# First layer of the key and value compression: matmuls with split operands, blocks as the stationary side

## The chip, the cores and the metric

One core of one Trainium2 chip runs the program. The metric is the time of one execution on the device in microseconds (us); the median of the runs is compared. TensorE is called PE here, VectorE DVE, ScalarE ACT, GpSimd POOL, and SyncE SP.

## The reference, cut to what matters

The kernel computes two transformer blocks for 512 tokens. The change is in the second, in the part that compresses keys and values: 31 overlapping blocks of 32 tokens for each of 2 heads are flattened, and go through a layer of 2048 by 256, a gelu and a layer of 256 by 64.

```
def compress_blocks(k, pe, w1, w2):
    B, G, S, dh = k.shape
    ratio = CMP_BLOCK // CMP_STRIDE
    chunks = k.reshape(B, G, S // CMP_STRIDE, CMP_STRIDE, dh)
    n_cmp = S // CMP_STRIDE - ratio + 1
    blocks = jnp.concatenate([chunks[:, :, j:j + n_cmp] for j in range(ratio)], axis=3)
    flat = (blocks + pe).reshape(B, G, n_cmp, CMP_BLOCK * dh)
    return jax.nn.gelu(flat @ w1) @ w2
...
    k_cmp = rope(compress_blocks(kc, pe_k, ck_w1, ck_w2), pos_c)
    v_cmp = compress_blocks(vc, pe_v, cv_w1, cv_w2)
```

`w1` is `cmp_k_w1_2` or `cmp_v_w1_2`. The sum over 2048 is 16 sums over 128 partitions: partitions 0 to 63 hold a token's 64 channels in the first half of a block, partitions 64 to 127 those of the second half, and j (0 to 15) is the token within the half.

## The kernel before

Each engine has one instruction stream, written out by hand, and the streams wait for each other through semaphores (`wait_ge`, `then_inc`). There is no scheduler: the order in the code is the order on the engine.

**Split operands.** Most products are taken in three matmuls. An f32 tile is split into a high part, rounded to the type fp32r by a copy on ACT (`high`, L1505), and a low part, the rest, by a subtraction on DVE (`low`, L1926); `three` (L853) then sums high by high, high by low and low by high. The weights come in units of 128 x 1024 (U2+0, U2+1, ... in the second block), through a ring of 5 raw places and 4 high places; the low part is written over the raw one. A unit's place is given free again when PE has used it, and the next transfer, the next `high` and the next `low` follow from that. Other matmuls, the transposes and the compression among them, take plain f32 operands.

**Order in the second block.** PE makes the projections kv2, kwvg and q2 (four units each, U2+0 to U2+11), then four times a group of 8 transposes (L1130) and a pool projection of 24 matmuls (units U2+12 to U2+15), then the compression's first layer (L1141), then the 16 transposes of the queries (L1151), then the gate projections ga 0 to 3 (from unit U2+16 on), the second layer (L1161, L1166), and so on.

**The first layer before.** For keys (m = 0), then values (m = 1), for each half c of the 256 hidden units and each j, one f32 matmul takes 128 x 128 of the weight as the stationary operand and the 62 blocks of both heads as the moving one. That is 64 matmuls, which the program issues as 128. The 62 columns of one j lie 16 elements apart in `blk`. ACT takes each result with the gelu (`take`, kinds hidk L1439 and hidv L1444), and its first gelu loads the function's table.

**Who feeds it.** SP brings the two weights in 16 pieces of 128 x 512 (L749), two behind each unit of u = U2+9 to U2+16, into the space of the gates gb (keys) and ga (values). DVE writes the blocks out of the transposed rows and adds the position table (L2184, four instructions for each of keys and values), with `low` of units between. It then makes the low parts of the transposed keys `kT` (L2194), turns the queries (`rope`, six instructions, L2154 to L2159; the second `rope_done`) and makes the low parts of U2+16 to U2+19. PE's transposes of the queries wait for that `rope_done`. ACT takes the pool projections (L1436) and makes `kT_hi` (L1660) between. POOL meanwhile forms the pool means, from the first taken pool projection on (L2550 to L2557); ACT reads them at L1689.

**Results in the other direction.** `AT` numbers the tiles of PE's two result banks 0 and 1; the list `A2` sets their order. A tile needs that of two before it to be taken (`a_free`), so ga 0 needs hidk's gelu and ga 1 needs hidv's.

## Time and profile before

| | us |
|---|---|
| median of 3 runs | 1046.78 |
| the runs | 1046.75 to 1049.96 |
| the profiled execution | 1047.31 |
| its span on the core | 1045.5 |
| PE busy | 1034.8 |
| DVE busy | 641.1 |
| ACT busy | 522.2 |
| POOL busy | 346.7 |

The span goes from the first to the last instruction; the time of the execution holds a little more. Matmuls overlap in the records: one of 512 columns lasts 0.39 us, and the next one starts 0.23 us after it. How fast PE goes is read from the starts, not from the durations.

### The profile page before, as it was taken

The page shows a single profiled execution, that of the slowest core. Times are in us where ns is not written, and L with a number is a line of the kernel's source. Part 1 is how long each engine was busy: PE and PEld are TensorE (multiplying, and loading weights), DVE is VectorE, ACT ScalarE, POOL GpSimd, SP SyncE. Part 2 cuts the span into 40 slices and gives each one's busy share as a digit, 9 for nine tenths or more (in the row PEclk, how much of TensorE's full clock was granted, in tenths as well). Part 3 has the DMA queues.
Part 4 walks back from the last instruction along what each step waited for, and adds up shares of the span by engine and source line. Part 5 has one row for each costly group of instructions (what it writes and reads, how often), then busy time and mean ns, then how long its engine had stood idle before and what let it go on. Part 6 is the DMA issues. An engine that isn't in the chain of part 4 may idle for free. (4 is left out here: it accounts for less than half of the span.)

```text
span 1045.5 us, 14416 instructions
## 1 busy us (share of the span) xinstructions
PE 1034.8 (99%) x5362; PEld 849.0 (81%) x5362; DVE 641.1 (61%) x1129; ACT 522.2 (50%) x945; POOL 346.7 (33%) x334
## 2 busy tenths in 40 slices
PE   9999999999999999999999999999999999999997
PEld 7788888888878898988787788888888888888885
DVE  5578998666765233514567888344322325999976
ACT  7454345455662333434567874224443446554554
POOL 0022110004330003700264520008779945753542
PEclk9999999999999999999999999999999999999999
DMA  9654322223320384133200461249999942443542
GB/s 331 117 113 118 101 81 71 71 59 124 133 91 1 109 262 141 41 81 81 61 1 2 125 223 55 81 132 326 352 355 339 329 139 61 151 135 137 201 181 82
DMA packets 99639, 146.26 MB, mean 140 GB/s; under 512 B 6209, under 2 KB 60225, under 8 KB 99569
## 3 DMA queue, kind: packets, MB, share of 16 engines
q1 hardware_dynamic: 86016, 129.70, 38.2%
q10 hardware_dynamic: 12768, 12.88, 3.9%
q0 software_dynamic: 784, 2.75, 1.7%
q8 instruction: 43, 0.70, 0.3%
q14 instruction: 28, 0.22, 0.1%
HBM read 123.69 MB, written 21.63 MB: 139 GB/s over the span
## 5 line engine op out<-in xcount | busy, mean ns | idle before, releaser
L2371 DVE TENSOR_TENSOR w_lo<-wring,w_hi 128x1024 fp32r<-128x1024 f32 x32 | 49.0, 1530 | 112.4 <-ACT w_hi L1780 112.4
L1926 DVE TENSOR_TENSOR u_lo<-wring,u_hi 128x1024 fp32r<-128x1024 f32 (+1 forms) x64 | 79.4, 1249 | 53.1 <-ACT u_hi L1505 52.5
L853 PE MATMUL bank<-u_hi,h_hi 128*128 128x512 f32 (+1 forms) x288 | 110.9, 385 | 0.1
L853 PE MATMUL bank<-u_hi,h_lo 128*128 128x512 f32 (+1 forms) x288 | 109.1, 379 | 0.0
L853 PE MATMUL bank<-u_lo,h_hi 128*128 128x512 f32 (+1 forms) x288 | 109.0, 378 | 0.0
L1505 ACT ACTIVATE u_hi<-wring 128x1024 fp32r<-128x1024 f32 (+1 forms) x64 | 65.8, 1032 | 82.7 <-PE bank L853 70.6
L853 PE MATMUL bank<-h_hi,w_lo 128*128 128x512 f32 (+2 forms) x272 | 104.5, 384 | 0.0
L853 PE MATMUL bank<-h_hi,w_hi 128*128 128x512 f32 (+2 forms) x272 | 104.4, 384 | 0.0
L853 PE MATMUL bank<-h_lo,w_hi 128*128 128x512 f32 (+2 forms) x272 | 104.3, 384 | 0.0
L853 PE MATMUL bank<-h_hi,u_hi 128*128 128x512 f32 x224 | 94.1, 420 | 0.3 <-ACT arena L1447 0.2
L1339 PE MATMUL bank<-s_hi,f_hi 128*128 128x512 f32 x224 | 88.5, 395 | 0.1
L1340 PE MATMUL bank<-s_hi,f_lo 128*128 128x512 f32 x224 | 88.5, 395 | 0.0
L1341 PE MATMUL bank<-s_lo,f_hi 128*128 128x512 f32 x224 | 88.2, 394 | 0.0
L853 PE MATMUL bank<-h_hi,u_lo 128*128 128x512 f32 x224 | 87.9, 392 | 0.0
L853 PE MATMUL bank<-h_lo,u_hi 128*128 128x512 f32 x224 | 87.5, 391 | 0.0
L1780 ACT ACTIVATE w_hi<-wring 128x1024 fp32r<-128x1024 f32 x32 | 33.9, 1059 | 95.4 <-PE bank L853 95.4
L2397 DVE TENSOR_TENSOR s_lo<-wring,s_hi 128x2048 fp32r<-128x2048 f32 (+1 forms) x32 | 67.2, 2098 | 13.8 <-ACT s_hi L1810 13.8
L2573 POOL TENSOR_SCALAR arena<-arena,stats 128x128 f32<-128x128 f32 (+3 forms) x64 | 40.7, 647 | 103.6 <-DVE stats L2327 103.5
L1810 ACT ACTIVATE s_hi<-wring 128x2048 fp32r<-128x2048 f32 (+1 forms) x32 | 54.4, 1699 | 25.9 <-PE bank L1341 25.8
L853 PEld LDWEIGHTS bank<-u_hi,h_hi 128*128 128x128 f32 x288 | 54.1, 188 | 11.4 <-issue 1.3
L853 PEld LDWEIGHTS bank<-u_lo,h_hi 128*128 128x128 f32 x288 | 54.1, 188 | 10.2
L853 PEld LDWEIGHTS bank<-u_hi,h_lo 128*128 128x128 f32 x288 | 54.1, 188 | 9.5
(351 smaller groups left out, 2459.4 us busy)
## 6 DMA issues: line engine op xcount, KB each, us to landing
wring<-in_w_in SPq DMA_DIRECT2D x60, 512.0 KB, 3.9
wring<-in_w_ff ACTq DMA_DIRECT2D x12, 1024.0 KB, 8.4
wring<-sums_kept SPq DMA_DIRECT2D x16, 768.0 KB, 4.2
wring<-in_w_ff SPq DMA_DIRECT2D x22, 512.0 KB, 6.1
wring<-in_w_ff SPq DMA_DIRECT2D x32, 256.0 KB, 3.3
sums_kept<-wring SPq DMA_DIRECT2D x22, 256.0 KB, 5.6
arena<-in_w_out SPq DMA_DIRECT2D x4, 1024.0 KB, 5.1
wring<-in_w_out SPq DMA_DIRECT2D x2, 2048.0 KB, 13.0
```

The lines of the kernel that those rows point to most:

```text
L853: last = mm(b, lhs, rhs, start=(start and n == 0), stop=(stop and n == 2))
L1339: mm(b, f[0][:, token], w[0][:, high], start=start, stop=False)
L1340: mm(b, f[1][:, token], w[0][:, high], start=False, stop=False)
L1341: return mm(b, f[0][:, token], w[1][:, lows], start=False, stop=stop)
L1505: run(u_hi[u % HI_UNITS][:, 0:unit_cols(u)], raw_unit(u), ACT.Copy).then_inc(u_hi_done, 1)
L1780: run(dst, src, ACT.Copy).then_inc(w_hi_done, 1)
L1810: run(s_hi[m % 4][:, 0:PAIR - at], pair_raw(m)[:, at:PAIR], ACT.Copy).then_inc(s_hi_done, 1)
L1926: v.tensor_tensor(u_lo[u % RAW_UNITS][:, 0:cols], raw_unit(u), u_hi[u % HI_UNITS][:, 0:cols].bitcast(F32), ALU.subtract).then_inc(u_lo_don ...
L2371: v.tensor_tensor(cut(w_lo[ring3(m)]), src, cut(w_hi[ring3(m)]).bitcast(F32), ALU.subtract).then_inc(w_lo_done, 1)
L2397: v.tensor_tensor(s_lo[pair_place(m)][:, at:PAIR], pair_raw(m)[:, at:PAIR], s_hi[m % 4][:, 0:PAIR - at].bitcast(F32), ALU.subtract)
L2573: g.tensor_scalar(place, place, den2[:, u:u + 1], gates[:, i, at:at + 1], ALU.mult, ALU.mult).then_inc(scaled, 1)
```

## The change

The first layer gets split operands, and the sides of the product are exchanged. The blocks' high and low parts stand side by side, 62 + 62 columns for each j (`blk_pair`), and are the stationary operand; the weight's high part, then its low part, 256 columns wide, are the moving one. Each of the 32 matmuls for keys and the 32 for values writes 124 rows of 256: rows 0 to 61 from the blocks' high parts, rows 62 to 123 from the low parts, with both parts of the weight summed. ACT copies that result (kinds rawk and rawv) into `hid_sum`. Then `add_halves` multiplies it by `fold`, two unit matrices one above the other, in plain f32, which adds the two halves and turns the result back to hidden units by blocks: two matmuls of 62 columns for keys, two for values. Those for keys stand ahead of the queries' transposes, those for values behind.

```
+            n62 = G2 * NC
+            for m, name in enumerate(("rawk", "rawv")):
+                pe.wait_ge(kc_lo_done, (8, 11)[m])
+                b = a_bank((name, 0))
+                for j in range(16):
+                    w_high = ckv_hi[m][j // 4][:, 256 * (j % 4):256 * (j % 4 + 1)]
+                    w_low = ckv_lo[m][:, 256 * j:256 * (j + 1)]
+                    for n, weight in enumerate((w_high, w_low)):
+                        last = mm(b[0:2 * n62, 0:256], blk_pair[m][:, 2 * n62 * j:2 * n62 * (j + 1)], weight,
+                                  start=(j == 0 and n == 0), stop=(j == 15 and n == 1))
+                last.then_inc(a_full, 1)
+
+            def add_halves(m):
                 b = a_bank((("hidk", "hidv")[m], 0))
                 for c in range(2):
-                    for j in range(16):
-                        last = mm(b[:, 64 * c:64 * c + G2 * NC], ckv[name][:, j, c * P:(c + 1) * P],
-                                  blk[m][:, :, :, j].rearrange("p g c -> p (g c)"), start=(j == 0), stop=(j == 15))
+                    last = mm(b[:, 64 * c:64 * c + n62], hid_sum[m][:, c * P:(c + 1) * P], fold[0:2 * n62, :], start=True, stop=True)
                 last.then_inc(a_full, 1)
 
+            add_halves(0)
             pe.wait_ge(rope_done, 2)
...
+            add_halves(1)
             for e in range(4):
                 t_unit("ga", e)
```

On ACT the high parts are added, four copies of 128 x 1024 for each weight and one of 128 x 992 for each set of blocks, the copies of the results, and a table load right behind the first of these (`A2` gets rawk and rawv ahead of hidk and hidv):

```
+                elif kind in ("rawk", "rawv"):
+                    m = ("rawk", "rawv").index(kind)
+                    act.wait_ge(rope_done, 2)
+                    last = run(hid_sum[m], b[0:2 * G2 * NC, 0:256], ACT.Copy)
...
+            def hidden_high(m):
+                act.wait_ge(ckv_in[m], 16 * 8)
+                for c in range(4):
+                    run(ckv_hi[m][c], ckv_raw[m][:, 1024 * c:1024 * (c + 1)], ACT.Copy).then_inc(kc_hi_done, 1)
+
+            def block_high(m):
+                act.wait_ge(t_free, TT[("kv", m, G2 - 1)] + 1)
+                if m == 0:
+                    act.wait_ge(t_full, TT[("kv", 1, G2 - 1)] + 1)
+                else:
+                    act.wait_ge(kc_lo_done, 8)
+                run(blk_part(m, 0), blk_flat[m], ACT.Copy).then_inc(kc_hi_done, 1)
...
+                        if (kind, k) == ("q2", 0):
+                            act.wait_ge(x_out, 16 * NT)
+                            hidden_high(0)
...
+                if m == 2:
+                    act.wait_ge(kc_lo_done, 10)
...
+                if tile == ("pool", 0):
+                    hidden_high(1)
+                if tile in (("pool", 1), ("pool", 2)):
+                    block_high(i - 1)
...
+                if kind == "rawk":
+                    nc.scalar.preload_act_table(ACT.Gelu_apprx_tanh)
```

On DVE the low parts are added, each a subtraction of the same size, and `fold`:

```
+            v.tensor_tensor(fold, ident[:, 0:G2 * NC], ident[:, G2 * NC:2 * G2 * NC], ALU.add).then_inc(kc_lo_done, 1)
+            for c in range(4):
+                hidden_low(0, c)
             for m in range(2):
...
                 low(U2 + 13 + m)
+                if m == 0:
+                    hidden_low(1, 0)
+                    hidden_low(1, 1)
+                else:
+                    block_low(0)
+                    hidden_low(1, 2)
+            low(U2 + 15)
             for m in range(4):
                 if m == 2:
-                    low(U2 + 15)
+                    block_low(1)
+                    hidden_low(1, 3)
```

SP issues the same 16 pieces, those of the values four at a time, behind two units where four had two each:

```
-                        if U2 + 9 <= u < U2 + 17:
-                            for piece in range(2 * (u - U2 - 9), 2 * (u - U2 - 9) + 2):
+                        if U2 + 9 <= u < U2 + 15:
+                            for piece in range(*{9: (0, 2), 10: (2, 4), 11: (4, 6), 12: (6, 8), 13: (8, 12), 14: (12, 16)}[u - U2]):
```

The blocks are written as before, with j innermost; the copy and the subtraction read them with j outermost (`blk_flat`, 16 elements from one read to the next) and write `blk_pair` in the order in which PE reads it. The rest of the change is places in memory: among others `ck_hi` in `x`, whose copy to memory (`x_out`) has to be out first, the pair for keys in the space of `dup` 0 and 1, and `hid_sum` in `junk`, where DVE's `rope` keeps its intermediate products.

How the streams stand, PE first, from the last pool projection to ga 0, before (the f32 matmuls of 62 columns are the first layer, those from `consts` the queries' transposes):

```order
L853 MATMUL bank<-h_lo,u_hi_79 128x512
L853 MATMUL bank<-h_hi,u_lo_73 128x512
L1141 MATMUL bank<-arena 128x62 x64
L1151 MATMUL bank<-consts,arena 128x128 x16
L853 MATMUL bank<-h_hi,u_hi_76 128x512
L853 MATMUL bank<-h_lo,u_hi_76 128x512
L853 MATMUL bank<-h_hi,u_lo_74 128x512
```

and now (32 rows each read `ck_hi` or `ck_lo`, and `cv_hi` or `cv_lo`; `junk` is `hid_sum`):

```order
L864 MATMUL bank<-h_hi,u_lo_80 128x512
L1155 MATMUL bank<-ck_hi,blk_pair_65 124x256
L1155 MATMUL bank<-ck_lo,blk_pair_65 124x256
...
L1155 MATMUL bank<-cv_hi_61,blk_pair_66 124x256
L1155 MATMUL bank<-cv_lo,blk_pair_66 124x256
...
L1162 MATMUL bank<-arena,junk 128x62 x2
L1172 MATMUL bank<-consts,arena 128x128 x16
L1162 MATMUL bank<-arena,junk 128x62 x2
L864 MATMUL bank<-h_hi,u_hi_83 128x512
```

In place of 64 f32 matmuls stand 64 of 256 columns, and two and two of `add_halves` around the transposes.

DVE from the last `low` ahead of the blocks (L2184) to the start of `rope` (L2154), before:

```order
L1926 TENSOR_TENSOR u_lo_75<-wring,u_hi_76 128x1024
L2184 TENSOR_TENSOR arena<-bank,small 64x496 x4
L1926 TENSOR_TENSOR u_lo_71<-wring,u_hi_77 128x1024
L2184 TENSOR_TENSOR arena<-bank,small 64x496 x4
L1926 TENSOR_TENSOR u_lo_72<-wring,u_hi_78 128x1024
L2194 TENSOR_TENSOR kT_lo<-bank,kT_hi 128x512 x2
L1926 TENSOR_TENSOR u_lo_73<-wring,u_hi_79 128x1024
L2194 TENSOR_TENSOR kT_lo<-bank,kT_hi 128x512 x2
L2154 TENSOR_TENSOR junk<-arena,consts 128x256
```

and now (L1976 is `low`, L2247 the blocks, L2265 `kT_lo`):

```order
L1976 TENSOR_TENSOR u_lo_82<-wring,u_hi_83 128x1024
L2235 TENSOR_TENSOR arena<-consts 128x62
L2229 TENSOR_TENSOR ck_lo<-arena,ck_hi 128x1024 x4
L2247 TENSOR_TENSOR arena<-bank,small 64x496 x4
L1976 TENSOR_TENSOR u_lo_78<-wring,u_hi_84 128x1024
L2229 TENSOR_TENSOR cv_lo<-arena,cv_hi_61 128x1024 x2
L2247 TENSOR_TENSOR arena<-bank,small 64x496 x4
L1976 TENSOR_TENSOR u_lo_79<-wring,u_hi_85 128x1024
L2233 TENSOR_TENSOR blk_pair_65<-arena,blk_pair_65 128x16x62
L2229 TENSOR_TENSOR cv_lo<-arena,cv_hi_62 128x1024
L1976 TENSOR_TENSOR u_lo_80<-wring,u_hi_86 128x1024
L2265 TENSOR_TENSOR kT_lo<-bank,kT_hi 128x512 x2
```

One addition for `fold`, eight subtractions for the weights and two for the blocks have come in (the last two, for the second set of blocks and the values' last quarter, stand right behind these rows and ahead of the last two `kT_lo`); the last unit's `low` has moved ahead of `kT_lo`.

ACT from the second pair of `kT_hi` to `q2T_hi`, before:

```order
L1660 ACTIVATE kT_hi<-bank 128x512 x2
L1436 ACTIVATE arena<-bank 128x512
L1505 ACTIVATE u_hi_79<-wring 128x1024
L1439 ACT_TABLE_LOAD
L1439 ACTIVATE arena<-bank 128x2x31 x2
L1444 ACTIVATE arena<-bank 128x4x31 x4
L1665 ACTIVATE q2T_hi<-bank 128x512 x4
```

and now (L1458 takes the last pool projection, L1531 is `high`):

```order
L1704 ACTIVATE kT_hi<-bank 128x512 x2
L1458 ACTIVATE arena<-bank 128x512
L1531 ACTIVATE u_hi_86<-wring 128x1024
L1462 ACTIVATE junk<-bank 124x256
L1744 ACT_TABLE_LOAD
L1462 ACTIVATE junk<-bank 124x256
L1465 ACTIVATE arena<-bank 128x2x31 x2
L1470 ACTIVATE arena<-bank 128x4x31 x4
L1709 ACTIVATE q2T_hi<-bank 128x512 x4
```

The table load now stands between the copies of the two results, and the gelus follow both.

## Rows read from the trace of the kernel before

**Rows 1.** The page's first part and its TensorE clock, in 40 slices.

```profile
PE 1034.8 (99%) x5362; PEld 849.0 (81%) x5362; DVE 641.1 (61%) x1129; ACT 522.2 (50%) x945; POOL 346.7 (33%) x334
...
PEclk9999999999999999999999999999999999999999
```

**Rows 2.** Timeline of PE about the first layer: start us, us, what, count.

```profile
424.93 14.43 PE L1141 MATMUL bank<-arena 128*128 128x62 f32 x128
439.18 1.93 PE L1151 MATMUL bank<-consts,arena 128*128 128x128 f32 x16
440.86 0.47 PE L853 MATMUL bank<-h_hi,u_hi 128*128 128x512 f32 x1
```

**Rows 3.** Timeline of PE: kwvg's 280 columns, from first to behind last; 256 columns.

```profile
365.28 0.29 PE L853 MATMUL bank<-u_hi,h_hi 128*128 128x280 f32 x1
...
377.74 0.40 PE L853 MATMUL bank<-u_hi,h_hi 128*128 128x512 f32 x1
...
560.77 0.28 PE L1242 MATMUL bank<-pt_lo,v_both 128*128 128x256 f32 x1
560.89 0.28 PE L1242 MATMUL bank<-pt_hi,v_both 128*128 128x256 f32 x1
561.01 0.28 PE L1242 MATMUL bank<-pt_lo,v_both 128*128 128x256 f32 x1
```

**Rows 4.** PE weight loads by line: ns least/median/most, first and last start.

```profile
L1141 PEld LDWEIGHTS bank<-arena x128: 188/192/192, 424.7 to 439.0; 128*128 128x128 f32 x128
...
L1242 PEld LDWEIGHTS bank<-pt_hi,v_both x80: 187/188/193, 521.4 to 612.3; 128*128 128x128 f32 x80
```

**Rows 5.** Timeline of DVE, 400 to 433 us; in brackets the idle time before.

```profile
400.15 2.79 DVE L2184 TENSOR_TENSOR arena<-bank,small 64x496 f32<-64x496 f32 x4 [14.38 <-PE bank L1130]
402.97 1.23 DVE L1926 TENSOR_TENSOR u_lo<-wring,u_hi 128x1024 fp32r<-128x1024 f32 x1
406.50 2.79 DVE L2184 TENSOR_TENSOR arena<-bank,small 64x496 f32<-64x496 f32 x4 [2.30 <-PE bank L1130]
...
414.98 1.29 DVE L2194 TENSOR_TENSOR kT_lo<-bank,kT_hi 128x512 fp32r<-128x512 f32 x2 [4.43 <-ACT kT_hi L1660]
...
421.32 1.29 DVE L2194 TENSOR_TENSOR kT_lo<-bank,kT_hi 128x512 fp32r<-128x512 f32 x2 [3.80 <-ACT kT_hi L1660]
422.53 0.91 DVE L2154 TENSOR_TENSOR junk<-arena,consts 128x256 f32<-128x256 f32 x1
...
425.25 1.51 DVE L2159 TENSOR_TENSOR arena<-junk 128x256 f32<-128x256 f32 x1
426.68 6.30 DVE L1926 TENSOR_TENSOR u_lo<-wring,u_hi 128x1024 fp32r<-128x1024 f32 x4
```

**Rows 6.** Timeline of ACT, 388 to 469 us.

```profile
388.89 1.06 ACT L1505 ACTIVATE u_hi<-wring 128x1024 fp32r<-128x1024 f32 x1 [4.38 <-PE bank L853]
...
406.06 0.60 ACT L1436 ACTIVATE arena<-bank 128x512 f32<-128x512 f32 x1 [4.80 <-PE bank L853]
...
412.42 0.60 ACT L1436 ACTIVATE arena<-bank 128x512 f32<-128x512 f32 x1 [4.82 <-PE bank L853]
...
432.29 1.28 ACT L1439 ACT_TABLE_LOAD   x1 [5.62 <-PE bank L1141]
433.59 0.34 ACT L1439 ACTIVATE arena<-bank 128x62 f32<-128x62 f32 x2
...
466.42 2.18 ACT L1689 ACTIVATE uT_hi<-arena 128x512 fp32r<-128x512 f32 x4
```

**Rows 7.** SP's last pieces of the keys' weight; issues by line, median us to landing.

```profile
378.35 1.05 SPq L749 DMA_DIRECT2D arena<-in_cmp_k_w  x2
...
arena<-in_cmp_k_w SPq DMA_DIRECT2D x8, 256.0 KB, 4.8
```

**Rows 8.** Timeline of POOL, towards the end of the pool means.

```profile
426.76 2.03 POOL L2551 TENSOR_TENSOR arena<-arena 128x511 f32<-128x511 f32 x1
...
437.39 1.27 POOL L2557 TENSOR_TENSOR arena<-arena 128x512 f32<-128x512 f32 x1
```

More of the change, by code:

```diff
@@ L216, in build @@
     A2 += [("pool", g) for g in range(4)]
-    A2 += [("hidk", 0), ("hidv", 0)]
+    A2 += [("rawk", 0), ("rawv", 0), ("hidk", 0), ("hidv", 0)]
     A2 += [("ga", e) for e in range(4)]
@@ L327, in build @@
         blk_at = used[0]
-        blk = {m: region(G2 * NC * 16).rearrange("p (g c j) -> p g c j", g=G2, c=NC) for m in range(2)}
+        blk_raw = [region(2 * G2 * NC * 16)[:, 0:G2 * NC * 16], arena[:, kT2_at + 2 * S:kT2_at + 2 * S + G2 * NC * 16]]
+        blk = [a.rearrange("p (g c j) -> p g c j", g=G2, c=NC) for a in blk_raw]
         hidk_at = used[0]
@@ L331, in build @@
         hidv = region(2 * G2 * 4 * NCP).rearrange("p (m g r c) -> p m g r c", m=2, g=G2, r=4)
+        fold = region(G2 * NC, used[0])
         kcn = region(G2 * 2 * HD).rearrange("p (g r d) -> p g r d", g=G2, r=2)
@@ L336, in build @@
         pmT = uT
+        attn_at = used[0]
         attnT = region(NT * 512).rearrange("p (c s) -> p c s", c=NT)
-        ckv = {"ck": gbT.rearrange("p e s -> p (e s)").rearrange("p (k n) -> p k n", n=256),
-               "cv": gaT.rearrange("p e s -> p (e s)").rearrange("p (k n) -> p k n", n=256)}
+        ckv_raw = [a.rearrange("p e s -> p (e s)") for a in (gbT, gaT)]
         ccw = region(2 * 2 * HD).rearrange("p (m k d) -> p m k d", m=2, k=2)
@@ L375, in build @@
         gb_at = ga_at + KC * S
+        ck_hi = half("ck_hi", 4096, ("x", 0))
+        cv_hi = [half("cv_hi0", 2048, ("arena", attn_at)), half("cv_hi1", 2048, ("arena", q2T_at))]
+        ckv_hi = [[ck_hi[:, 1024 * c:1024 * (c + 1)] for c in range(4)],
+                  [cv_hi[c // 2][:, 1024 * (c % 2):1024 * (c % 2 + 1)] for c in range(4)]]
+        ckv_lo = [half("ck_lo", 4096, ("arena", gb_at)), half("cv_lo", 4096, ("arena", ga_at))]
+        BLK = G2 * NC * 16
+        blk_pair = [half(f"blk_pair{m}", 2 * BLK, ("arena", (NT * 512, blk_at)[m]))[:, :] for m in range(2)]
+        blk_part = lambda m, part: blk_pair[m].rearrange("p (j h n) -> p h j n", j=16, h=2)[:, part, :, :]
+        blk_flat = [a.rearrange("p (n j) -> p j n", j=16) for a in blk_raw]
+        hid_sum = [junk[0:2 * G2 * NC, 512 + 256 * m:768 + 256 * m] for m in range(2)]
         uT_hi = half("uT_hi", 4 * S, ("arena", gb_at + 2 * S))
@@ L1135, in _ @@
             pe.wait_ge(t_free, TT[("kv", 1, G2 - 1)] + 1)
-            for m, name in enumerate(("ck", "cv")):
-                pe.wait_ge(ckv_in[m], 16 * 8)
+            n62 = G2 * NC
[10 more added lines that the diff above has]
+            def add_halves(m):
                 b = a_bank((("hidk", "hidv")[m], 0))
                 for c in range(2):
-                    for j in range(16):
-                        last = mm(b[:, 64 * c:64 * c + G2 * NC], ckv[name][:, j, c * P:(c + 1) * P],
-                                  blk[m][:, :, :, j].rearrange("p g c -> p (g c)"), start=(j == 0), stop=(j == 15))
+                    last = mm(b[:, 64 * c:64 * c + n62], hid_sum[m][:, c * P:(c + 1) * P], fold[0:2 * n62, :], start=True, stop=True)
                 last.then_inc(a_full, 1)
+            add_halves(0)
             pe.wait_ge(rope_done, 2)
@@ L1183, in _ @@
             pe.wait_ge(t_free, TT[("q2", 1)] + 1)
-            pe.wait_ge(kc_lo_done, 1)
+            pe.wait_ge(kc_lo_done, 12)
             for i in range(NT):
@@ L2174, in _, with hidden_low, block_low @@
                 low(U2 + u)
+            def hidden_low(m, c):
+                dve.wait_ge(kc_hi_done, 4 * m + c + 1)
+                cut = slice(1024 * c, 1024 * (c + 1))
+                v.tensor_tensor(ckv_lo[m][:, cut], ckv_raw[m][:, cut], ckv_hi[m][c].bitcast(F32), ALU.subtract).then_inc(kc_lo_done, 1)
+            def block_low(m):
+                dve.wait_ge(kc_hi_done, 9 + m)
+                v.tensor_tensor(blk_part(m, 1), blk_flat[m], blk_part(m, 0).bitcast(F32), ALU.subtract).then_inc(kc_lo_done, 1)
+            v.tensor_tensor(fold, ident[:, 0:G2 * NC], ident[:, G2 * NC:2 * G2 * NC], ALU.add).then_inc(kc_lo_done, 1)
+            for c in range(4):
+                hidden_low(0, c)
             for m in range(2):
@@ L2234, in _ @@
             last.then_inc(t_free, 1)
-            dve.wait_ge(kc_hi_done, 1)
+            dve.wait_ge(kc_hi_done, 11)
             v.tensor_tensor(kcT_lo[:, :], kcT.rearrange("p g r c -> p (g r c)"), kcT_hi[:, :].bitcast(F32), ALU.subtract).then_inc(kc_lo_done, 1)
```

5 lines of the change are left out of this document (2 added, 3 removed).

## Prediction

> **What bounds the kernel now.** I read the page's first part before anything else: PE is busy for 1034.8 of 1045.5 us, and its granted clock is at full speed, 2.4 GHz, in all 40 slices [rows 1]. DVE and ACT are busy for 61% and 50%. So the time is the length of PE's own stream, and a change counts by what it takes out of that stream, unless a feeder falls so far behind that PE must wait. Next the timeline of PE about the first layer [rows 2]. The layer's 128 issues start at 424.93 and the queries' transposes at 439.18: 14.25 us without a gap, 0.111 us for each issue. The transposes take until 440.86, when ga 0 starts. The last view is the timelines of DVE and ACT from 388 us on [rows 5, 6]: both are idle several times here, and what ends an idle time is nearly always PE. They are led by PE, and have room.
>
> **What leaves PE's stream.** The 64 f32 matmuls, in 128 issues: 14.25 us [rows 2].
>
> **What comes in: 64 matmuls of 256 columns.** The nearest row is the value product of the later attention, also split operands, 256 moving columns: starts at 560.77, 560.89 and 561.01, so 0.12 us each [rows 3]. That is a short run. For a long one I take the kwvg projection: 4 units x 4 tiles x 2 x 3 = 96 matmuls of 280 columns in 377.74 - 365.28 = 12.46 us, 0.130 us each [rows 3]. With fewer columns the new ones can't well be slower than that, and I don't expect them below the 0.111 us of an f32 issue of 62 columns, which is the shortest spacing in [rows 2, 3] of anything that multiplies. So 64 x 0.12 = 7.68 us, with ends of 7.1 and 8.3 us. The stationary side has 124 columns in place of 128, for which I take nothing off.
>
> Here the rows and a rule differ. The rows show 0.12 us from start to start at 256 columns, at the granted clock of 2.4 GHz. The Trainium skill, "TensorE: Matmul & The Clock Gate", section "Back-to-back issue gap", gives columns over 2.4 plus 2.5 ns for a single gap, and says that pairs of weight load and matmul are spaced otherwise. By that gap alone 64 would take an estimated 7.0 us and the result would be 0.7 us lower. The trace decides, and the sum keeps 7.68.
>
> **The four matmuls of add_halves.** They are plain f32, 62 moving columns, like those that leave. 64 of those were 128 issues, so these are 8 issues: 8 x 0.111 = 0.89 us. From below they could cost half, if a single issue does for a matmul (0.45); from above, 1.5 us, if each pair also waits 0.3 us for its operand. I take 0.9.
>
> **The sum on PE.** -14.25 + 7.68 + 0.89 = -5.68, rounded to -5.6 us for two more borders between kinds of matmul. If nobody is late, everything behind comes 5.6 us sooner. The stages behind are led by PE too (PE is at 99% over the whole span), and the transfers there start on PE's releases, so I expect them to move along and give nothing back.
>
> **Is the first operand there?** The keys' weight lands last. Its last two pieces are issued from 378.35 on, until 379.4, and take 4.8 us: about 384.2 [rows 7]. On ACT `hidden_high(0)` stands ahead of the `high` that started at 388.89 after 4.38 us of idle time [rows 6]; ACT is free from 384.5. Four copies of 1.06 us at the most (price of that `high`) are 4.2 us: over at 388.8, and that `high` is not late. The four subtractions of DVE, 1.23 us each by the row at 402.97, and `fold` are 5.1 us; they fall into the 14.38 us of idle time that ended at 400.15 [rows 5]. The values' weight is on SP in 8 more issues behind two units, some 0.5 us each; the units' own transfers wait for PE between them, so nothing queues. ACT's `hidden_high(1)` needs 4.2 of the 4.80 us of idle time that ended at 406.06, `block_high(0)` lies in the 4.82 us up to 412.42, `block_high(1)` in the next such gap [rows 6]. For a block's copy the nearest row is again 1.06 us for 1024 contiguous elements; its 992 elements are read 16 apart, and for that I allow up to twice the price, 2.1 us. It still fits.
>
> **DVE's row of work up to the transposes of the queries.** This is the tightest place, since `rope` stands behind all of it and PE and now ACT's first result copy wait for `rope`. From 402.97 on come four subtractions of the values' weight (4 x 1.23 = 4.9) and two for the blocks (2 x 1.23 = 2.5): 7.4 us, or 9.8 with the blocks at twice the price. DVE's idle times before `rope` were 2.30 + 4.43 + 3.80 = 10.5 us [rows 5]. In order: two weights' quarters after the `low` at 402.97, over at 406.7 where DVE was wanted at 406.50; then `low`, a block and a quarter and a `low`, over at about 414.3, where ACT's `kT_hi` is awaited until 414.98; then a block and a quarter, over at 418.9, where `kT_hi` is awaited until 421.32. So `rope` starts at 422.5 as before and ends at 425.25 + 1.51 = 426.8. PE wants the keys' operands at 424.9 (there at 414, four counts earlier) and the values' at 424.9 + 3.8 = 428.8 (there at 419). It reaches the transposes at 424.93 + 7.68 + 0.45 = 433.1, so `rope` has 6.3 us in hand.
>
> **ACT behind it.** The keys' result is full at 428.8. Its copy of 256 columns is between the 0.34/2 us of the gelu's 62 columns and the 0.60 us of 512 [rows 6], say 0.4: 429.3. The table load of 1.28 us runs until 430.6, while PE multiplies for the values. The values' result is full at about 432.8, copied at 433.3; PE wants it behind the transposes, at 434.8. The keys' gelu ends at about 434.0, and ga 0, which needs it, is due at 435.3. With the table load behind it that gelu would be just in time. The waits that the change adds stand ahead of others: behind `kc_lo_done` in front of the third `kT_hi` stand the last pool projection's copy and a `high`; behind `rope_done` in front of the first result copy stand the table load, both gelus and `q2T_hi`. Both are met by 3 us or by 2.
>
> **POOL.** Its pool means end at 437.39 + 1.27 = 438.7 [rows 8] and ACT wants the last of them at about 466.4 - 5.6 = 460.8 [rows 6]: no matter.
>
> **Rivals.** (a) *The weight loads bind.* A weight load lasts 188 to 192 ns in every such row [rows 4]. If two in a row couldn't overlap here, 64 x 0.188 = 12.0 us come in, and -14.25 + 12.0 + 0.9 leaves -1.3: 1045.5. Against it: loads of the same length stand beside the spacings of 0.111 and 0.12 us. 4%.
> (b) *Slower: DVE is locked out by POOL.* The first of `rope`'s six instructions, a product of two tiles in SBUF while POOL adds, takes 0.91 us and the last 1.51, and a run of four `low` 6.30 us, 1.58 each, where one costs 1.23 [rows 5]. Some waiting is there already, about 0.4 us for each. A POOL addition lasts up to 2.03 us [rows 8]. If each DVE instruction with two SBUF operands from 408 us on waited for a whole one (4 new, 2 `low`, 6 of `rope`), that were 12 x 2.03 = 24.4, plus 4.9 of new work, less 4.43 + 3.80 of idle time: `rope` 21 us late, PE waiting 14.7 us, and 1041.2 + 14.7 = 1055.9. It decides from 6.3 us of lateness on, and makes the kernel slower from 6.3 + 5.6 = 11.9 us on. By the rows the lateness is 4 x 0.4 + 4.9 - 8.2, below zero. 2%.
> The Trainium skill, "SBUF — State Buffer", section "Who interferes with whom", states this lock: a DVE instruction with two SBUF inputs and a GpSimd one that reads SBUF block each other for whole instructions. By its letter the 1055.9 would be possible; the trace agrees that there is waiting and shows a fifth of it.
> (c) *The gain is given back later*, by a transfer or by DVE in the attention or the feed-forward stage that doesn't follow PE's releases. PE's 99% speaks against it; the busy time counts drains, though, and can cover short waits. If half or all of 5.6 us is lost, the time is 1044.0 to 1046.8. 5%.
> (d) *The change doesn't save on PE what it says*: an added border or a late result copy costs 1 to 2 us: 1042.2 to 1043.2. 7%.
>
> **How the numbers follow.** The sum is made against the profiled execution: 1047.31 - 5.6 = 1041.7. The median of the runs is 0.5 us under that execution, at 1046.78, so 1041.2 is my number. The forecast has 82%, the rivals 18%. The bounds of the costs, 7.1 to 8.3 and 0.45 to 1.5, give 1040.2 to 1042.4. Reaching over (d) and a little noise on the low side, the range is 1040.0 to 1043.2. 0.3%, about what a measurement of this kernel can tell from no change, is 3.1 us: faster by more needs a time under 1043.6. That holds for the forecast and (d), and a little of (c): 90%. Within: (a) and most of (c), 7%. Slower: (b) and what I have not seen, 3%.
>
> **What would show it.** PE's new line should have starts 0.12 us apart and cover 7.7 us; behind it two times 0.45 us, with no idle time ahead of either or of the transposes; ga 0 should start 5.6 us earlier against the start of the layer. DVE's `rope` should start within 1 us of where it did. Wrong would be spacings at 0.19 (a), idle time of PE ahead of the transposes behind DVE (b), or ga 0 early and the end not (c).

## The result and the profile after

The kernel after takes 1041.67 us in the median of six runs (1040.6 to 1042.39), the kernel before 1046.78 (1046.6 to 1049.96). The ratio is 0.9946, with a 95% interval of 0.9935 to 0.9957: 5.1 us less, where the prediction had 5.6. The profiled execution of after took 1042.39 us with a span of 1040.6. The page's first part and the clock of after, beside [rows 1]:

```profile
PE 1029.2 (99%) x5306; PEld 843.2 (81%) x5306; DVE 660.3 (63%) x1140; ACT 533.9 (51%) x957; POOL 350.7 (34%) x334
...
PEclk9999999999999999999999999999999999999999
```

PE is busy 5.6 us less, DVE 19.2 us and ACT 11.7 us more, and the clock row has its highest digit in all 40 slices. Timeline of PE about the first layer after (start us, us, what, count), beside [rows 2]; L1155 is the new layer, L1162 `add_halves`, L1172 the queries' transposes:

```profile
424.94 0.28 PE L1155 MATMUL bank<-ck_hi,blk_pair 128*124 128x256 f32 x1
425.06 0.28 PE L1155 MATMUL bank<-ck_lo,blk_pair 128*124 128x256 f32 x1
...
432.50 0.55 PE L1162 MATMUL bank<-arena,junk 124*128 124x62 f32 x4
432.89 1.92 PE L1172 MATMUL bank<-consts,arena 128*128 128x128 f32 x16
434.65 0.56 PE L1162 MATMUL bank<-arena,junk 124*128 124x62 f32 x4
435.01 0.47 PE L864 MATMUL bank<-h_hi,u_hi 128*128 128x512 f32 x1
```

No row has a bracket for idle time, and the starts follow each other evenly: PE waited for nothing here. The 64 matmuls take 432.50 - 424.94 = 7.56 us (0.118 each), the first pair of `add_halves` 0.39, the second 0.36. ga 0 starts at 435.01 in place of 440.86. The layer begins 0.01 us later than before, so this place gives 5.86 us. The PE weight loads of the new line (ns least/median/most):

```profile
L1155 PEld LDWEIGHTS bank<-ck_hi,blk_pair x16: 184/184/187, 424.7 to 428.4; 128*124 128x124 f32 x16
```

They are about as long as those in [rows 4], and yet there is one for every 0.118 us: they overlap, as the loads of the old layer did at a spacing of 0.111. Timeline of ACT after, beside [rows 6]:

```profile
407.51 1.95 ACT L1582 ACTIVATE blk_pair<-arena 128x992 fp32r<-128x992 f32 x1
...
428.93 0.38 ACT L1462 ACTIVATE junk<-bank 124x256 f32<-124x256 f32 x1 [2.24 <-PE bank L1155]
429.33 1.28 ACT L1744 ACT_TABLE_LOAD   x1
432.70 0.38 ACT L1462 ACTIVATE junk<-bank 124x256 f32<-124x256 f32 x1 [2.09 <-PE bank L1155]
433.15 0.34 ACT L1465 ACTIVATE arena<-bank 128x62 f32<-128x62 f32 x2
```

The keys' gelu is over at 433.5, 1.5 us ahead of ga 0. Timeline of DVE after, beside [rows 5] (L2233 the blocks' low parts, L2229 a quarter of the weight's, L2265 `kT_lo`, L2204 to L2209 `rope`):

```profile
410.47 2.92 DVE L2233 TENSOR_TENSOR blk_pair<-arena,blk_pair 128x992 fp32r<-128x992 f32 x1
...
417.74 1.90 DVE L2233 TENSOR_TENSOR blk_pair<-arena,blk_pair 128x992 fp32r<-128x992 f32 x1
419.56 1.57 DVE L2229 TENSOR_TENSOR cv_lo<-arena,cv_hi 128x1024 fp32r<-128x1024 f32 x1
421.33 1.29 DVE L2265 TENSOR_TENSOR kT_lo<-bank,kT_hi 128x512 fp32r<-128x512 f32 x2 [0.20 <-ACT kT_hi L1704]
422.54 1.26 DVE L2204 TENSOR_TENSOR junk<-arena,consts 128x256 f32<-128x256 f32 x1
...
426.75 0.44 DVE L2209 TENSOR_TENSOR arena<-junk 128x256 f32<-128x256 f32 x1
```

Of the 10.5 us that DVE was idle here, 0.20 is left, and `rope` still starts where it did. It ends at 426.75 + 0.44 = 427.19.

**Where some of it went.** Matched matmul by matmul, after runs 5.85 us ahead of before at ga 0, and 5.0 us ahead from 704.83 on. The PE row of after there, the last token tile of the first feed-forward layer:

```profile
704.83 0.33 PE L864 MATMUL bank<-h_hi,w_hi 128*128 128x128 f32 x1 [0.59 <-DVE h_lo L1999]
```

This wait has no counterpart before. PE waits for the last `h_lo` (the low part of the layer's input), which DVE makes while POOL starts its pair sums (additions of two halves of a weight). Two timelines of DVE, after and then before:

```profile
701.45 3.33 DVE L1999 TENSOR_TENSOR h_lo<-arena,h_hi 128x512 fp32r<-128x512 f32 x2
```

```profile
706.89 2.39 DVE L1949 TENSOR_TENSOR h_lo<-arena,h_hi 128x512 fp32r<-128x512 f32 x2
```

### The profile page after: what moved, and what is told of

Read it like the earlier page. It is cut to its first block and busy times, and to the rows that moved or that the text cites. A ratio compares the mean times of both kernels' runs of the same rounds, so it can differ in the third digit from the quotient of the medians.

```text
span 1040.6 us, 14333 instructions
## 1 busy us (share of the span) xinstructions
PE 1029.2 (99%) x5306; PEld 843.2 (81%) x5306; DVE 660.3 (63%) x1140; ACT 533.9 (51%) x957; POOL 350.7 (34%) x334
## 5 line engine op out<-in xcount | busy, mean ns | idle before, releaser
L2442 DVE TENSOR_TENSOR w_lo<-wring,w_hi 128x1024 fp32r<-128x1024 f32 x32 | 51.2, 1599 | 109.8 <-ACT w_hi L1830 109.8
L1976 DVE TENSOR_TENSOR u_lo<-wring,u_hi 128x1024 fp32r<-128x1024 f32 (+1 forms) x64 | 80.8, 1272 | 52.0 <-ACT u_hi L1531 51.4
L1531 ACT ACTIVATE u_hi<-wring 128x1024 fp32r<-128x1024 f32 (+1 forms) x64 | 65.8, 1032 | 79.7 <-PE bank L864 57.7
```

The source lines that it names most:

```text
L1531: run(u_hi[u % HI_UNITS][:, 0:unit_cols(u)], raw_unit(u), ACT.Copy).then_inc(u_hi_done, 1)
L1976: v.tensor_tensor(u_lo[u % RAW_UNITS][:, 0:cols], raw_unit(u), u_hi[u % HI_UNITS][:, 0:cols].bitcast(F32), ALU.subtract).then_inc(u_lo_don ...
L2442: v.tensor_tensor(cut(w_lo[ring3(m)]), src, cut(w_hi[ring3(m)]).bitcast(F32), ALU.subtract).then_inc(w_lo_done, 1)
```

## Does the late stage take part of the gain?

The rival (c) was that the gain is given back later. One theory: what the profiled execution of after lost at 704.83 is a matter of that execution, the moment at which POOL's first sum falls among the last `h_lo`. The other: it happens in most runs and explains why 5.1 us were timed where the layer gives 5.9. `e1_again` is the kernel after once more. `e2_hold` is after, and `e3_hold_before` is before, with POOL's pair sums held until the last `h_lo` is made:

```
+            pool.wait_ge(h_lo_done, halves("h3", NT - 1, 1) + 1)
             for j in range(NP):
                 pair_sums(j)
```

> The changed kernel once more, unchanged, beside the others of this call. Its six times so far lie in two groups, 1040.6 to 1041.1 and 1042.2 to 1042.4, and its profiled execution is of the upper one. Theory L (POOL and DVE shut each other out at the start of the feed-forward stage, as it happens to fall): two groups again, median between 1040.6 and 1042.4. Rival (chance of the first chip): one group, spread under 0.5 us. On PE both expect the first layer at 0.118 us a matmul, 7.6 us in all.

> The changed kernel, and POOL's first sum of two weight halves (pair_sums(0)) waits until DVE has made the last h_lo of the feed-forward input. Theory L: DVE's last two h_lo take 1.3 us in place of 3.3, PE's wait of 0.59 us ahead of the last token tile goes, the values fall into one group at 1040.6 to 1041.1. Rival R (the 0.8 us is lost for another reason, such as an input that comes late from memory): the wait on h_lo stays and the time stays near 1041.7. Rival S: POOL's sums start some 5 us later and something behind them is late, 1042 to 1046.

> The kernel before with the same wait of POOL. There DVE's last two h_lo took 2.39 us and PE showed no wait for them. Theory L: no gain, 1046.6 to 1047.0, since it was just in time. Rival R2 (PE did lose there as well, hidden in the overlap of the records): 0.3 to 0.8 us faster, about 1046.2.

| | us, median (range) | ratio to before, interval | span |
|---|---|---|---|
| e1_again | 1042.12 (1041.6 to 1044.17) | 0.9958, 0.9946 to 0.9971 | 1039.8 |
| e2_hold | 1041.94 (1040.58 to 1043.58) | 0.9953, 0.994 to 0.9967 | 1038.8 |
| e3_hold_before | 1046.83 (1046.47 to 1048.07) | 1.0, 0.9991 to 1.0008 | 1044.8 |

The kernel before, run beside them, has 1047.1. The expectations on the spread did not come true: the times of e1_again form no two groups and lie further apart than 0.5 us, and those of e2_hold did not gather at 1040.6 to 1041.1. Neither profiled execution shows the wait for `h_lo`. In e1_again the lead over before is 5.9 us at ga 0 (against the layer's start) and still that at the end. The hold makes the two last `h_lo` short; timeline of DVE in e2_hold:

```profile
700.56 1.29 DVE L1999 TENSOR_TENSOR h_lo<-arena,h_hi 128x512 fp32r<-128x512 f32 x2
```

So the mechanism is real, 3.33 us against 1.29. It is not confined to the one execution either. PE's wait for `h_lo` in two of the runs below (us in total, times, longest), e5_halves_behind, then e10_rows:

```profile
PE bank L864 <- DVE h_lo L1999: 0.3, 1, 0.3
```

```profile
PE bank L864 <- DVE h_lo L1999: 0.5, 1, 0.5
```

e11_wide and e12_no_low lose 0.2 us there; e4, e6, e7, e8 and e9 lose nothing, nor does e1_again. That is five traces of eleven without the hold, with 0.2 to 0.6 us. But the hold doesn't make either kernel measurably faster, the runs with it scatter as much as those without, and with it in both kernels the medians are 1046.83 - 1041.94 = 4.9 us apart, no more than without. So the second theory falls: the wait comes in some executions, and it does not explain why 5.1 us were timed. What is between 5.9 us in the layer and 5.0 to 5.2 us in the medians is not settled. The profiled executions differ by about as much in places that have nothing to do with the change: in the first 23 us, where the first transfers land, they stand 0.4 us ahead of before (e2_hold) to 0.2 us behind it (e1_again); a transfer after 610 us is another such place (below, e12_no_low).

## What makes the layer short: exchange, split, or both?

The prediction did not say what either would give alone. Theory X: each has a price of its own by rows and only both together pay. Theory Y: one of them carries the gain. `e6_split_only` has split operands but the old sides, 192 matmuls of 62 columns in three products per j, and no raw tiles or `add_halves`:

```
+                for c in range(2):
+                    for j in range(16):
...
+                        for n, (weight, part) in enumerate(((w_high, b_high), (w_high, b_low), (w_low, b_high))):
+                            last = mm(b[:, 64 * c:64 * c + n62], weight, part, start=(j == 0 and n == 0), stop=(j == 15 and n == 2))
```

`e7_exchange_only` has the new sides with plain f32 operands, 32 matmuls of 256 columns that the program issues as 64, and takes the preparation of high and low parts out:

```
+                for j in range(16):
+                    last = mm(b[0:n62, 0:256], blk[m][:, :, :, j].rearrange("p g c -> p (g c)"), ckv_raw[m][:, 256 * j:256 * (j + 1)],
+                              start=(j == 0), stop=(j == 15))
```

`e11_wide` keeps the old sides and takes the blocks' high and low parts together as 124 moving columns, 128 matmuls; the products with the low parts are computed but not added to the result:

```
+                            last = mm(b[:, 128 * c:128 * c + 2 * n62], weight, blk_pair[m][:, 2 * n62 * j:2 * n62 * (j + 1)],
```

> The changed kernel with split operands but without the exchange: the weight's 128 x 128 pieces are the stationary side, the blocks' 62 columns the moving one, three products each, 192 matmuls; no copies of a result, no add_halves. Theory X (a matmul costs its moving columns, but never less than about 0.11 us, so only the exchange makes split operands pay): 192 x 0.11 = 21 us for the layer, ga 0 21.1 + 1.7 us behind its start, kernel 12.7 us slower than the changed one, about 1054. Rival Y (the split alone brings the gain, since each f32 matmul is issued twice and an fp32r one once, and short ones follow closer): 192 x 0.06, about 11 us, 1044.

> The changed kernel with the exchange but without the split: 32 plain f32 matmuls, blocks (62 columns, 16 elements apart) stationary, weight of 256 columns moving; result copied and turned back by the same four small matmuls with a unit matrix. No high and low parts are made. Theory X: an f32 matmul goes out in two issues of 256 columns with twice the passes, 64 x 0.22 = 14 us, plus 0.8: 0.5 us slower than the kernel before, about 1047.3. Rival Z (the exchange alone brings the gain): 64 x 0.118 = 7.6 us as in the changed kernel, 1041.5.

> Split operands without the exchange, with the blocks' high and low parts side by side as 124 moving columns: 2 halves x 16 x 2 parts of the weight for each of keys and values, 128 matmuls; the products with the blocks' low parts are computed but left out of the result, and there is no raw tile and no add_halves. Theory X (the floor of 0.111 us for a weight load with its matmul holds here too, at full clock): 128 x 0.111 = 14.2 us, as long as the layer before, time 1046 to 1047.5. Theory Y (the clock falls to 1.2 GHz after some 5 us, as it did in the 62-column run of e6_split_only): about 5 us at 0.111 and the other 83 matmuls at 0.21, 22 us together, time about 1055, and the granted clock near 0.5 in the layer.

Timelines of PE, e7_exchange_only, then e11_wide (its last matmul of the layer and the transposes):

```profile
424.89 14.08 PE L1152 MATMUL bank<-arena 128*62 128x256 f32 x64
438.90 0.65 PE L1159 MATMUL bank<-consts,junk 62*128 62x62 f32 x4
```

```profile
425.44 0.22 PE L1156 MATMUL bank<-blk_pair,ck_hi 128*128 128x124 f32 x1
...
439.57 0.28 PE L1156 MATMUL bank<-blk_pair,cv_lo 128*128 128x124 f32 x1
439.68 1.94 PE L1172 MATMUL bank<-consts,arena 128*128 128x128 f32 x16
```

Stretches of e6_split_only (us, then busy us and count of each engine, granted clock of PE, DMA share, GB/s), and its PE timeline behind the layer:

```profile
core 0: us, PE busy (x) PEld busy (x) DVE busy (x) ACT busy (x) POOL busy (x), PEclk, DMA share, GB/s
425.00:430.00 5.00, 5.00 (x46) 4.96 (x44) 4.96 (x6) 1.54 (x2) 4.77 (x6) 1.00 0.38 105
430.00:440.00 10.00, 10.00 (x49) 10.00 (x49) 4.35 (x3) 0.00 (x0) 9.52 (x12) 0.50 0.00 0
...
461.61 3.21 PE L1173 MATMUL bank<-consts,arena 128*128 128x128 f32 x16
```

| kernel | operands | issues x columns | us each | layer, us | time, us |
|---|---|---|---|---|---|
| before | f32 | 128 x 62 | 0.111 | 14.25 | 1046.78 |
| e7_exchange_only | f32 | 64 x 256 | 0.219 | 14.0 | 1048.11 |
| e6_split_only | split | 192 x 62 | 0.111, then 0.21 | 36.4 | 1071.03 |
| e11_wide | split | 128 x 124 | 0.111 | 14.24 | 1048.06 |
| after | split | 64 x 256 | 0.118 | 7.56 | 1041.67 |

The three forms between the first and the last row were timed once each. The kernel before took 1047.48 us beside e6 and e7, and 1047.13 beside e11.

Theory X holds for the layer in e7 and e11, with one miss in e6. Three forms are at 0.111 us whether they move 62 or 124 columns, in f32 or split: up to there the columns cost nothing. What sets this least spacing was not varied; each issue has its own weight load, and the pair of the two is my guess. Exchange alone makes half as many issues of four times the columns, and an f32 issue of 256 columns costs 0.219 us. A split one costs 0.118, barely over the 0.111. So the gain is that 64 issues do what 128 did, each at nearly the least price; it needs the exchange for the width and the split for the price of the width.

Two times missed their expectations though the layer met them. e7_exchange_only was to take about 1047.3 and took 1048.11: its small matmuls with the transposes between them take 441.97 - 438.90 = 3.07 us up to ga 0, where after needs 2.51. e11_wide was to take 1046 to 1047.5 and took 1048.06: its ga 0 comes 15.93 us behind the layer's start, as before, and its layer started 0.5 us later than in the profiled execution of before.

The miss is e6_split_only. At 0.111 us its 192 matmuls would take 21.3 us. They started so, 44 of them from 425.22 to 430 us, and from 430 us on the granted clock was 0.50, that is 1.2 GHz, with 47 starts in 10 us, until behind the layer; even the transposes took 3.0 us (461.61 to 464.58) in place of 1.7. By the records PE was busy in all of that time and ahead of it. The kernel before, 128 issues of 62 columns in a row at the same spacing, kept 2.4 GHz, and so did e11_wide. What sets the three apart for the clock stays open: no run varied it alone, and e6_split_only ran once, so a chance of that execution isn't ruled out.

## How far does a shorter layer carry?

`e12_no_low` leaves out the 32 products with the weight's low part. The preparation on ACT and DVE is as in after, so PE alone gets faster:

```
-                    for n, weight in enumerate((w_high, w_low)):
...
+                    last = mm(b[0:2 * n62, 0:256], blk_pair[m][:, 2 * n62 * j:2 * n62 * (j + 1)], w_high,
+                              start=(j == 0), stop=(j == 15))
```

> The kernel after without the 32 products with the weight's low part; what the DVE and ACT prepare is as before. Theory X (PE's stream is the bound, nothing is late): 32 x 0.118 = 3.8 us less in the layer, but the queries' transposes then come due at 429.1, and the keys' raw copy waits for rope, which ends near 427.2: copy over at 427.7, first add_halves at 428.7 or so, just not late. ga 0 at about 431.3, the end 3.8 us earlier than after: 1037.4 to 1038.4. Theory Y (the margin is used up): PE idles 0.5 to 1.5 us ahead of the first add_halves, ga 0 at 432 to 433, time 1038.5 to 1040.

Timeline of PE in e12_no_low (L1161 is `add_halves` there):

```profile
424.97 2.06 PE L1154 MATMUL bank<-ck_hi,blk_pair 128*124 128x256 f32 x16
...
428.76 0.55 PE L1161 MATMUL bank<-arena,junk 124*128 124x62 f32 x4
...
431.27 0.47 PE L864 MATMUL bank<-h_hi,u_hi 128*128 128x512 f32 x1
...
616.80 0.50 PE L864 MATMUL bank<-pm_hi,br_hi 128*128 128x512 f32 x1 [0.92 <-DVE br_lo L1980]
```

Locally theory X is right to 0.02 us: the layer takes 428.76 - 424.97 = 3.79 us, ga 0 starts 3.77 us earlier against the layer's start than in after, and there is no idle time ahead of `add_halves`. The time is 1039.08, in the range of theory Y, but not by Y's mechanism: 0.92 us go at 616.80. What stands behind it is a weight piece of the branch product. First SP's issue of it and ACT's copy (which waits for it) in e12_no_low, then the same two in after:

```profile
609.46 0.51 SPq L692 DMA_DIRECT2D wring<-in_w_branch_pool  x1
...
614.42 1.06 ACT L1538 ACTIVATE br_hi<-wring 128x1024 fp32r<-128x1024 f32 x1 [2.40 <-DMA wring<-in_w_branch_pool]
```

```profile
613.18 0.51 SPq L692 DMA_DIRECT2D wring<-in_w_branch_pool  x1
...
617.32 1.06 ACT L1539 ACTIVATE br_hi<-wring 128x1024 fp32r<-128x1024 f32 x1 [1.57 <-DMA wring<-in_w_branch_pool]
```

The issue moved with PE, 3.7 us earlier. But from issue to copy it is 5.0 us here, 4.1 in after, 4.0 in before and 3.6 in e4_no_table; over all thirteen other traces it is 3.6 to 4.1. PE gets there as `br_lo` is finished in after and in before. So the loss comes from one transfer that landed late, and the stage has no reserve against such a landing. Whether it was chance, or whether the shorter layer brings it about, one execution doesn't show.

## The order around the transposes

`e4_no_table` takes the early table load out, `e5_halves_behind` puts the keys' `add_halves` behind the transposes, with the load kept:

```
-                if kind == "rawk":
-                    nc.scalar.preload_act_table(ACT.Gelu_apprx_tanh)
```

```
-            add_halves(0)
             pe.wait_ge(rope_done, 2)
...
+            add_halves(0)
             add_halves(1)
```

> The changed kernel without the early table load: it is then made at the first gelu, behind both copies of the results. Read from the timeline, not from the time. My sum: keys' halves full at 433.0, table until 434.4, gelu until about 435.05, ga 0 due at 435.01: PE waits between 0 and 0.2 us. Rival: the load is on the path in full, 1.3 us.

> The kernel after with the keys' add_halves moved behind the queries' transposes (both pairs then stand there, the early table load is kept). Theory X: ga 0 needs the tile before the last, the keys' gelu, to be taken. The keys' second add_halves matmul would end near 434.9, the gelu (0.34 us for its two instructions, about 0.7 us with the semaphores) near 435.5, and PE would show an idle time of 0.4 to 1.1 us ahead of ga 0; ga 0 starts at 435.4 to 436.1 in place of 435.0, the end is later by as much. Theory Y: the gelu is hidden behind the values' pair of add_halves and the matmul pipeline; ga 0 starts within 0.2 us of the kernel after.

ACT in e4_no_table:

```profile
433.16 1.28 ACT L1465 ACT_TABLE_LOAD   x1
434.45 0.34 ACT L1465 ACTIVATE arena<-bank 128x62 f32<-128x62 f32 x2
```

e4_no_table: 1041.18 us, ga 0 at 435.03, no idle time. The gelu now ends at 434.8, 0.2 us ahead of ga 0: just in time, as the prediction said it would be with the load in that place. PE, then ACT in e5_halves_behind:

```profile
433.91 1.00 PE L1162 MATMUL bank<-arena,junk 124*128 124x62 f32 x8
435.05 0.47 PE L864 MATMUL bank<-h_hi,u_hi 128*128 128x512 f32 x1
...
434.57 0.34 ACT L1465 ACTIVATE arena<-bank 128x62 f32<-128x62 f32 x2 [1.81 <-PE bank L1162]
```

Its layer started at 424.60, so ga 0 comes 10.44 us behind it, where after has 10.07: 0.37 us later, just under theory X. The time is 1041.98. So the early load alone is worth nothing measurable, the place of the keys' `add_halves` alone 0.4 us. Taking both back together, where the table load would stand ahead of a gelu that is already late, was not tried.

## How much room has rope?

The prediction gave `rope` 6.3 us. `e8_late3` and `e9_late9` put three and nine more subtractions of two f32 operands in SBUF (128x1024, into a place that nobody reads) ahead of it:

```
+            for _ in range(3):
+                step(v.tensor_tensor(junk[:, 0:1024], q2[:, 0:1024], q2[:, 1024:2048], ALU.subtract))
```

> The changed kernel with three extra DVE subtractions of 128 x 1024 ahead of rope for the queries; they change no result. Each takes 1.2 to 1.8 us, so rope ends 4 to 5 us later, at 431 to 432, while PE wants it at 432.5. Theory: PE loses nothing or at most 0.5 us. Rival (POOL's adds and DVE's shut each other out for whole instructions): each extra one waits for a POOL add too, 3 x 2.5 and rope's six 2 us each, rope ends after 440 and PE waits 7 us or more.

> The same with nine extra subtractions: 11 to 15 us later, rope ends at 438 to 442. Theory: PE's first add_halves waits from 432.5 until 0.5 us behind rope's end, 6 to 10 us, nearly all of it seen in the time (1048 to 1052): the point from which the change would be slower than before lies about 11 us of lateness. Rival: something else gives first (a unit's low part for ga 0), and PE waits longer than rope is late.

In e8_late3, DVE, then PE:

```profile
422.89 6.31 DVE L2269 TENSOR_TENSOR junk<-arena 128x1024 f32<-128x1024 f32 x3
...
433.50 0.66 PE L1162 MATMUL bank<-arena,junk 124*128 124x62 f32 x4 [0.48 <-ACT junk L1462]
```

The extras took 2.1 us each and not 1.2 to 1.8, so `rope` ended at 432.96, later than expected, and PE's next matmul started 0.54 us behind it, through ACT's copy of the keys' result. Without extras that matmul comes at 432.50, so `rope` may end at 432.50 - 0.54 = 431.96, and ends at 427.19: the room is 4.8 us, not 6.3. By the layer's start ga 0 came 0.7 us later than in after; the time, 1042.22, doesn't show that.

In e9_late9: DVE's extras, POOL's work beside them, PE, and a stretch with the clock:

```profile
424.38 17.70 DVE L2269 TENSOR_TENSOR junk<-arena 128x1024 f32<-128x1024 f32 x9
...
434.71 1.07 POOL L2623 COPY arena<-arena 128x1 f32<-128x1 f32 x1
435.74 1.03 POOL L2624 TENSOR_TENSOR arena<-arena 128x511 f32<-128x511 f32 x1
...
447.44 1.11 PE L1162 MATMUL bank<-arena,junk 124*128 124x62 f32 x4 [12.92 <-ACT junk L1462]
448.34 3.36 PE L1172 MATMUL bank<-consts,arena 128*128 128x128 f32 x16
...
440.00:450.00 10.00, 2.56 (x12) 2.57 (x13) 9.93 (x10) 2.28 (x5) 6.33 (x7) 0.50 0.00 0
```

It took 1058.14 us, and `rope` ended at 446.9; both are beyond the expectation (1052 and 442). Its layer started at 426.79, 1.85 us later than in after: in its first 30 us PE waited 0.51 and 0.64 us, and the granted clock was then 0.50 for 3.4 us. Against after, and counted from the layer's start, `rope` ends 17.9 us later. Less the room of 4.8 that makes 13.1 us, and the row shows 12.92. PE was idle, the granted clock fell to 0.50, and the transposes took 3.20 us in place of 1.76, the first pair of `add_halves` 0.90 in place of 0.39. Together ga 0 is 15.0 us later than in after, 9.2 later than before. So the slower outcome of rival (b) exists, at a lateness that this kernel doesn't have, and its price is more than the wait: the slow clock adds 2 us.

The extras cost 2.10 us each in e8_late3 and 1.97 in e9_late9, where the same subtraction of the weight's quarters, without POOL beside it, takes 4.62 / 4 = 1.16 (in after, from 385.83 on). One by one, seven of the nine took 2.08 to 2.20, those beside POOL's additions and its subtraction, and the two beside its multiplication 1.23 and 1.50. POOL alternates with them: a copy of a single column that takes 0.18 us elsewhere takes 1.07 beside them, then an addition of 1.03. Each waits out the other's whole instruction. The Trainium skill, "SBUF — State Buffer", section "Who interferes with whom", says that a DVE instruction with two SBUF inputs and a GpSimd one that reads SBUF exclude each other; these rows agree. The price is 0.9 to 1.0 us for each, near POOL's undisturbed 1.03, though, and not the 2.03 of [rows 8]. That one holds a wait of POOL's own: in the kernel before, DVE's first `low` at 426.68 lasts until 427.89, and POOL's addition from 426.76 until 428.79.

## The order of the blocks

The blocks are written by DVE with j innermost, and copy and subtraction read them 16 elements apart. `e10_rows` turns that round, so that the writes are spread out:

```
-        blk = [a.rearrange("p (g c j) -> p g c j", g=G2, c=NC) for a in blk_raw]
+        blk = [a.rearrange("p (j g c) -> p g c j", g=G2, c=NC) for a in blk_raw]
...
-        blk_flat = [a.rearrange("p (n j) -> p j n", j=16) for a in blk_raw]
+        blk_flat = [a.rearrange("p (j n) -> p j n", j=16) for a in blk_raw]
```

> The kernel after with the blocks laid out with j outermost, so that block_high and block_low read contiguously and the block writes of DVE (four of 64x496 for each set) are the ones that are strided instead. Theory X: the spacing of 16 elements is what makes block_high take 1.95 us: it falls to about 1.0 us on ACT, block_low on DVE from 1.9 to 2.9 to about 1.2 to 1.6, and the four writes go from 2.79 us together up to 3 to 4. PE and the time don't change (1041 to 1042.5), since neither was waited for. Theory Y: the length comes from something else (three-dimensional views as such, contention): block_high stays at 1.9 us or more.

In e10_rows: DVE, ACT, PE.

```profile
399.87 4.58 DVE L2247 TENSOR_TENSOR arena<-bank,small 64x496 f32<-64x496 f32 x4 [9.36 <-PE bank L1141]
...
413.70 1.19 DVE L2233 TENSOR_TENSOR blk_pair<-arena,blk_pair 128x992 fp32r<-128x992 f32 x1
...
407.23 1.03 ACT L1582 ACTIVATE blk_pair<-arena 128x992 fp32r<-128x992 f32 x1
...
413.84 0.50 PE L864 MATMUL bank<-h_hi,u_hi 128*128 128x512 f32 x1 [0.60 <-DVE u_lo L1976]
```

Theory X is right about the cause: 1.95 us become 1.03 on ACT, and the two subtractions 1.19 and 1.57 in place of 2.92 and 1.90. Not all of the 2.92 is the order: POOL's subtraction from 409.74 until 411.70 lies across the start of that subtraction, at 410.47. The eight writes go from 2.79 to 4.58 and 4.53 us for each four, more than X allowed. X was wrong that PE would see nothing: DVE saves 2.1 us and pays 3.5, the payment stands ahead of a `low`, and PE waits 0.60 us for it. The time was 1042.86 us, of which 0.5 us is the wait for `h_lo` at 705.34. By PE's wait of 0.60 us, and not by this one time, the order of the kernel after is the better one. The Trainium skill, "SBUF — State Buffer", section "Specifications (TRN2)", says that SBUF is read in lines of 16 bytes and wants two hits in each for its full rate; reads 64 bytes apart at 1.95 against 1.03 us agree with it.

## Why the prediction was right, and where it wasn't

- **What bounds the kernel: right.** PE's stream is the length; e12_no_low took 3.8 us out of it and its span is 3.3 us shorter than that of after, in spite of 0.9 us for one late transfer.
- **The 64 matmuls: right.** 7.56 us against 7.68; 0.118 each, within 7.1 to 8.3. The row of three short starts in [rows 3] was the right one to take and the 280-column run was too high.
- **`add_halves`: a bit high.** 0.39 + 0.36 = 0.75 us, borders included, against 0.89 and 0.1 for borders. The sum, 5.6, met 5.86 in the layer.
- **From the layer to the time: the step that was off.** "I expect them to move along and give nothing back" held in e1_again, not in the profiled execution of after, which lost 0.8 us, nearly all at 704.83. The median has 5.1. Against the predicted 1041.2 the time is 1041.67. The sum on PE was too small by 0.26 us and the way to the median lost 0.75, so part of the closeness is luck. Rival (c) is there in small, 0.8 us in that execution where it spoke of 2.8 to 5.6. Its cause is shown for that execution, and the same wait stands in four other traces; what the medians lose is not explained by it.
- **ACT: right,** with the blocks at 1.95 and 2.00 us, inside the "up to 2.1".
- **DVE before `rope`: right in its end, by luck in its terms.** `rope` ended at 427.19 against 426.8. The added work was 5.13 us for the values' quarters and 4.82 for the blocks, 9.95 and not 7.4: the prediction's second figure, 9.8. It fitted only because the idle time was 10.5.
- **The room of `rope`: wrong,** 4.8 us and not 6.3. The prediction measured it to the transposes and left out that the keys' `add_halves` stands ahead of them and needs ACT's copy, which needs `rope` too.
- **The wait beside POOL: wrong both ways.** 0.4 us for each DVE instruction is an average over a stretch in which POOL often does something else; beside POOL's additions it was 0.9 to 1.0 for the extras of e9_late9. And 2.03 us as its upper end counted POOL's own waiting.
- **Rival (a): refuted** by the spacing of 0.118 us beside loads of 184 ns.
- **Rival (d): did not come.** Behind the layer's start nothing of PE's new work was late, and the place gave 5.86 us.
- **What it would have cost to be wrong about the clock** stood nowhere. e6_split_only and e9_late9 show it at half, in a neighbouring form of this change and in a wait of 12.9 us.

## What to carry to other kernels

Count issues before columns: where issues have a least spacing, here 0.111 us, narrow moving sides waste it, and exchanging the operands so that the wide one moves halves the number of issues; but look up what each data type charges for the width. Where a wait is moved, measure the room to the first instruction on the bounding engine that depends on it through any engine, not to the one with the wait in its code. Subtractions of two SBUF operands on DVE beside POOL additions are to be priced at DVE's own time plus about one of POOL's, here 1.16 + 1.03 against 2.08 to 2.20 measured.

## What was new about the hardware

- The granted clock fell to 1.2 GHz in the one execution of 192 split matmuls of 62 columns, with PE busy throughout by the records; f32 issues of 62 columns and split ones of 124 at the same 0.111 us kept 2.4 GHz.
- An issue of 256 columns: 0.219 us in f32, 0.118 split. An issue of 62 to 124 columns: 0.111 in either.
- Reading 16 elements apart made an ACT copy of 992 elements 1.9 times as long (1.95 against 1.03 us); writing so made DVE's blocks 1.6 times as long (4.58 against 2.79).
- The time from issue to use of one and the same 256 KB weight piece was 3.6 to 4.1 us in thirteen executions and 5.0 in one.
